# Hybrid decoder block on 8 cores: weight casts cut into small pieces, and three weights loaded one by one

**Profiler page.** How to read it: one execution, slowest core, us unless ns; L and a number is a source line. 1 busy time by engine, 2 the same in 40 slices (tenths; PEclk the granted TensorE clock), 3 DMA queues, 4 the chain that set the end, 5 groups by cost and what they waited for, 6 DMA issues and landing times.

```text
span 1801.2 us, 30290 instructions; the slowest of 8 cores (1765.6 to 1801.2 us)
## 1 busy us (share of the span) xinstructions
PE 1627.1 (90%) x8528; PEld 780.7 (43%) x8528; DVE 1192.3 (66%) x2341; ACT 833.1 (46%) x1695; POOL 538.7 (30%) x784
## 2 busy tenths in 40 slices
PE   3789889698769669999899999999999999999997
PEld 1345435354423224444344444444444444444433
DVE  4465556474753537777797877878778787786763
ACT  3342444154332546666555445454454544544431
POOL 5655515554200000000143333333223333333320
PEclk9778799899889879999999999999999999999999
DMA  7567888647764786566654454555555545453412
GB/s 173 109 138 132 191 165 154 177 147 152 183 163 158 166 189 181 179 175 177 238 161 175 127 189 151 160 186 153 183 158 158 184 151 192 158 150 125 139 71 85
DMA packets 172486, 288.30 MB, mean 160 GB/s; under 512 B 111904, under 2 KB 114080, under 8 KB 171040
## 3 DMA queue, kind: packets, MB, share of 16 engines
q1 hardware_dynamic: 162624, 236.41, 43.0%
q0 software_dynamic: 4512, 31.07, 11.9%
q10 hardware_dynamic: 5184, 18.88, 3.5%
HBM read 241.86 MB, written 61.87 MB: 169 GB/s over the span
## 4 chain that ended last, share of the span: by engine, by line
PE 71%; DMA 12%; DVE 5%; SPq 5%; issue 4%; ACT 2%; DVEq 0%; ACTq 0%; POOLq 0%; POOL 0%
PE pmb L269 69%; DMA t<-t 5%; DMA x<-t 5%; SPq L1118 5%; DMA t<-x 3%; DVE t L804 1%; PE pmb L317 1%; ACT t L516 1%; PE ptb L388 1%; DVE t L761 0%; PE ptb L277 0%; DVE t L766 0%; DVE t L807 0%; ACT t L471 0%; ACT t L482 0%
## 5 line engine op out<-in xcount | busy, mean ns | idle before, releaser
L269 PE MATMUL pmb<-t,t 128*128 128x512 bf16 x6816 | 1525.2, 386 | 108.2 <-DMA t<-t 70.5
L269 PEld LDWEIGHTS pmb<-t,t 128*128 128x128 bf16 x6816 | 672.2, 99 | 932.3 <-issue 199.1
L1023 POOL TENSOR_TENSOR t<-t 128x512 bf16<-128x512 f32 x176 | 231.2, 1313 | 400.7 <-ACT t L554 347.8
L804 DVE SCALAR_TENSOR_TENSOR t<-pmb,t,t 128x511 f32<-128x511 f32 x352 | 261.9, 744 | 105.3 <-POOL t L1015 81.3
L548 ACT ACTIVATE t<-pmb,t 128x512 f32<-128x512 f32 x352 | 274.8, 785 | 77.2 <-PE pmb L269 77.1
L807 DVE SCALAR_TENSOR_TENSOR t<-pmb,t,t 128x510 f32<-128x510 f32 x352 | 263.3, 748 | 38.5 <-DVE t L804 2.3
L766 DVE TENSOR_TENSOR t<-pmb,t 128x512 f32<-128x512 f32 x192 | 130.7, 687 | 155.7 <-PE pmb L269 155.6
L471 ACT ACTIVATE t<-t 128x1024 bf16<-128x1024 f32 x132 | 139.3, 1055 | 188.5 <-DVE t L766 161.3
L1015 POOL TENSOR_TENSOR t<-t,t 128x2 f32<-128x2 f32 x264 | 68.6, 260 | 440.0 <-ACT t L548 372.5
L554 ACT ACTIVATE t<-t 128x512 f32<-128x512 f32 x176 | 110.6, 628 | 73.4 <-DVE t L807 73.2
L547 ACT COPY t<-pmb 128x2 f32<-128x2 f32 x264 | 41.4, 157 | 170.4 <-PE pmb L269 170.1
(11 more groups left out here) (84 smaller groups left out, 908.5 us busy)
## 6 DMA issues: line engine op xcount, KB each, us to landing
t<-wub SPq DMA_DIRECT2D x176, 512.0 KB, 3.8
t<-x SPq DMA_DIRECT2D x128, 512.0 KB, 5.4
x<-t SPq DMA_DIRECT2D x64, 512.0 KB, 3.5
t<-x ACTq DMA_DIRECT2D x32, 512.0 KB, 10.8
out<-t SPq DMA_DIRECT2D x32, 512.0 KB, 5.0
wub<-w_up POOLq DMA_DIRECT2D x4, 2816.0 KB, 31.7
t<-t SPq DMA_DIRECT2D x256, 32.0 KB, 3.8
t<-w_down POOLq DMA_DIRECT2D x1, 5632.0 KB, 42.1
```

Of the source, the lines that this page charges most:

```text
L269: ins = e.matmul(out, lhsT=l, rhs=r, start=(i == 0), stop=(i == n - 1))
L804: e.scalar_tensor_tensor(out=a[:, 1:512], in0=bk[:, 0:511], scalar=vcol(V_FW + ch * 3 + 1), in1=a[:, 1:512], op0=ALU.mult, op1=ALU.add).th ...
L1023: e.tensor_tensor(out=actT[b % 2][:, j, :], in0=aGV[n % NA][:, 0, :], in1=aGV[n % NA][:, 1, :], op=ALU.mult).then_inc(*fgt.ev((b, j)))
```

**Timings so far.**

- time, median of 3 runs (lowest to highest): 1795.95 us (1792.12 to 1797.11)
- the profiled execution's own time: 1802.73 us
- its span, slowest core: 1801.2 us (the other cores 1765.6 to 1796.9)
- TensorE busy: 1627.1 us (90%)
- mean granted TensorE clock, slowest core: 0.950
- issues of the four w_up casts: 120.6 to 292.9 us
- issue of the w_q cast: 432.6 us
- issue of the w_v and the w_o cast: 484.3 and 485.0 us
- issue of the w_down cast: 605.0 us
- TensorE's waits for `DMA t<-t` at 160 to 225, 225 to 282, 282 to 346, 346 to 394 us: 9.0, 1.9, 17.0, none
- the same at 394 to 450, 450 to 515, 515 to 600, 600 to 660 us: 6.0, 14.7, 2.5, 19.4

**Computes.**

```python
for l in range(DEPTH):                               # DEPTH = 1; x: (16, 2048, 1024) float32
    h = rmsnorm(x, norm_mix_g[l])
    u = h @ w_in[l]                                  # 1024 -> 1536
    y_conv = conformer_conv_mixer(u[..., :1024], ...)  # GLU, causal depthwise conv (31 taps), LayerNorm, silu
    y_pool = pooling_mixer(u[..., 1024:], ...)       # trailing means over 2/4/8/16 minus the token, per-group matmul
    x = x + jnp.concatenate([y_conv, y_pool], axis=-1) @ w_out[l]
    h = rmsnorm(x, norm_xattn_g[l])
    mem_n = rmsnorm(mem, norm_mem_g[l])              # 256 memory tokens per sequence
    x = x + memory_cross_attention(h, mem_n, w_q[l], w_kv[l], w_o[l])   # 4 heads of 256
    h = rmsnorm(x, norm_ffn_g[l])
    x = x + conv_ffn(h, w_up[l], ffn_dw_w[l], ffn_dw_b[l], w_down[l])   # 1024 -> 2*2816, conv of 3 taps, silu gate, -> 1024
return rmsnorm(x, norm_final_g)
```

**Modification.**

`w_up` is cast in 22 pieces of 128 rows instead of 4 of 704: one behind each pooling group of blocks 1 to 5 and behind the first two groups of block 6. w_q, formerly issued behind w_k at the last block's pooling, is issued when the last convolution is done; w_v when the keys' matmuls are done; w_o when the first head of `fold_q` is done. `w_down` goes in 11 pieces, one behind every second row tile of attention, the last behind tile 22. The bytes are the same.

```diff
                     e.tensor_tensor(out=plT[b % 2][:, g, :].rearrange("p (a m) -> p a m", a=4), in0=z[:, :, 4:132], in1=u[:, :, 4:132],
                                     op=ALU.subtract).then_inc(*pled.ev((b, g)))
+                    if b and (b - 1) * 4 + g < NFF:
+                        cast_wup((b - 1) * 4 + g)
...
-            def cast_wup(i):
-                e.dma_start(out=dwub[i * 704:(i + 1) * 704], in_=dw_up[i * 704:(i + 1) * 704]).then_inc(*d_wub[i].ev(0, 16))
+            def cast_wup(j):
+                e.dma_start(out=dwub[j * 128:(j + 1) * 128], in_=dw_up[j * 128:(j + 1) * 128]).then_inc(*d_wub[j // 6].ev(0, 16))
...
                         e.dma_start(out=wk[:, :, i * 512:(i + 1) * 512], in_=dw_k[:, :, i * 512:(i + 1) * 512]).then_inc(*d_wk[i].ev(0, 16))
-                    e.dma_start(out=wqt[:], in_=dw_qt).then_inc(*d_wqt.ev(0, 16))
                 halo(it)
                 tree(it)
-                if 1 <= it <= 4:
-                    cast_wup(it - 1)
             e.wait_ge(*m_conv.at((NB - 1, 3)))
+            e.dma_start(out=wqt[:], in_=dw_qt).then_inc(*d_wqt.ev(0, 16))
+            e.wait_ge(*m_k.at(KD - 1))
             e.dma_start(out=wv[:], in_=dw_v).then_inc(*d_wv.ev(0, 16))
+            e.wait_ge(*m_a.at((0, 7)))
             e.dma_start(out=wo[:], in_=dw_o).then_inc(*d_wo.ev(0, 16))
             e.wait_ge(*m_vw.at((1, 7, 1)))
-            e.dma_start(out=wdn[:], in_=dw_down).then_inc(*d_wdn.ev(0, 16))
+            for i in range(NFF // 2):
+                e.wait_ge(*xo.at((2 * i + 2, 1)))
+                e.dma_start(out=wdn[:, 2 * i:2 * i + 2], in_=dw_down[:, 2 * i:2 * i + 2]).then_inc(*d_wdn.ev(0, 16))
...
                 if n < NFF:
-                    e.wait_ge(*d_wub[j * 128 // 704].at(0))
-                    e.wait_ge(*d_wub[(j * 128 + 127) // 704].at(0))
+                    e.wait_ge(*d_wub[j // 6].at(0))
```

**Outcome.** Run time went down by 1.1%.

The changed kernel takes 1767.16 us (median of four, 1766.33 to 1786.66) against 1794.03 us (1787.6 to 1797.11): 26.9 us less. The ratio is 0.9885, 95% interval 0.9838 to 0.9931. The interval leaves 1 out, so it is faster, but by little more than half of the 48 us forecast by the medians, and by less than half by the ratio (0.0115 x 1794 = 21 us).

A forecast was written before the change was run, and what follows sets the result against it. TensorE was taken as full from 650 us, so gains lay in earlier SBUF-to-SBUF waits. Savings of 20, 10, 3 and 15 us less 4 give 44, plus 4 for clock: 48 off, 1748 us, 8 in 10 between 1725 and 1778.

The forecast's parts named there:

- The mechanism: First 650 us: transfers from SBUF to SBUF that TensorE waits for (70.5 us) are slow where a large cast is in flight.
- A piece of w_up: Mixer: one small cast should hold a transfer up by 5.8 us, about a quarter of a large cast's delay.
- The step that failed: Shuffle at 485 us: competes with w_q alone, half the bytes, so about 10 of 14.7 us of wait go.
- The mixer: Up to the last convolution: less waiting in blocks with casts and at 394 to 450 us, perhaps a higher clock.
- 20 us of waits off: Mixer blocks with casts: of 27.9 us of waits (9.0, 1.9, 17.0), 20 go.
- 4 us given back by the two blocks that get casts now: Mixer blocks 5 and 6: they get casts now and lose 4 us.
- 3 us off for w_q's absence: Mixer, 394 to 450 us: w_q is gone from there, so about 3 of 6.0 us of waits go.
- 4 us for the clock: Mixer: fewer gaps may raise the granted clock a little, worth 4 us.
- Attention: Transpose at 613 us: w_down is gone but six w_up tiles load there; about 15 of 19.4 us go.
- from 650 us on the change adds nothing: From 650 us on: TensorE is full and the change adds nothing that it waits for.

**Why the prediction was right in direction and too large.**

**Main cause of the gain.** Large casts held up the transfers that TensorE waits for, and small ones spread over the stage hold them up less. Cutting w_up took 15 to 21 us of TensorE's idle time out of the mixer (with w_up back in four casts it was idle for 103.5 us up to the last convolution, mean of the cores, against 82.2 to 88.2 us in three runs with the pieces). Cutting w_down is worth 14.5 us in its stage (with w_down back in one load, attention's stretch took 259.2 us instead of 244.7). Loading w_q, w_v and w_o later is worth nothing: with those three as before, the kernel took 1766.74 us, at a ratio of 0.9824 to the original, against 1767.16 us and 0.9885 for the change as made. Each of these runs put back the size of the loads and their times together, so what size and spacing do apart from each other was not shown.

**The mechanism: right.** The prediction read the stores of 30 and 32 us and the transpose of 35 us as held up by casts. With w_down whole, a transpose issued 8 us behind it took 32.68 us and landed at 597.82 + 32.68 = 630.5 us; the load itself landed at 589.72 + 39.9 = 629.6 us. With w_down in pieces no transpose of the whole kernel takes more than 10.6 us on the slowest core, or 11.3 us on any. From issue to landing, before and changed, each on its slowest core:

```profile
DMA to landing us min/median/max: 2.8/3.6/34.9
...
DMA to landing us min/median/max: 2.8/4.7/10.6
```

A piece of w_up was priced at 5.8 us, "about a quarter" of a cast, though 512 of 2816 KB is under a fifth; it took 7.7 us to land (median).

**The step that failed: w_q, w_v and w_o.** The prediction took 10 of the 14.7 us of wait in front of the last but one output projection, and that wait did shrink, from 11.8 to 1.2 us on average. What it left out is the next shuffle. It asked whether the later loads would come too late for their own users; they did not. It did not ask what transfers would be in flight beside them at their new times. Released by the first head of the folding of w_q, w_o was issued at 498.06 us, 0.6 us ahead of the last block's 16 shuffle transfers, and these needed 23.14 us to leave the queue. The wait in front of the last projection rose from 2.5 to 15.9 us: 10.6 us won, 13.4 us lost, and the stretch from the last convolution to attention's first exponential 2.8 us longer where 10 us off were forecast. With w_o alone moved behind that shuffle, the transfers left in 11.06 us, the wait was 4.6 us and the stretch 116.6 us instead of 127.1 (124.3 before the change): 7.7 of the 10 us that the sum had counted.

**The mixer: the sum came out, its terms did not.** Forecast were 20 us of waits off, 4 us given back by the two blocks that get casts now, 3 us off for w_q's absence and 4 us for the clock, 23 us in all; the last convolution came 24.3 us earlier in the profiled executions. That agreement is luck. TensorE's waits for transfers from SBUF to SBUF up to there fell from 29.9 to 22.4 us (mean of the cores), by 7.5 us where 19 were forecast, and all its idle time fell by 11.5 us. The other 12.8 us are busy time for the same instructions, where 4 were forecast for the clock. On the slowest core of each kernel (the waits up to 470 us; then, up to the last convolution, busy us of TensorE, its weight loads, VectorE, ScalarE and GpSimd with counts, granted clock, share of the transfer engines, GB/s):

```profile
PE pmb L269 <- DMA t<-t: 33.9, 5, 17.0
0.00:483.50 483.50, 383.74 (x2633) 213.26 (x2634) 269.44 (x447) 191.42 (x328) 232.78 (x293) 0.88 0.73 157
```

```profile
PE pmb L269 <- DMA t<-t: 28.8, 6, 7.1
0.00:458.60 458.60, 367.19 (x2634) 204.53 (x2634) 270.36 (x447) 190.91 (x328) 240.01 (x310) 0.93 0.72 161
```

The granted clock from 100 to 460 us rose from 0.90 to 0.935 (mean of the cores). That the change raised it is not shown: with w_down back in one load, a program that is the changed one up to there, TensorE was idle least of all (82.2 us) and yet its clock was as low as before, with 380.0 us busy, against 364.0 in the changed kernel and 376.8 before.

The waits did not vanish but were evened out: the output projections of successive blocks start 53 to 54 us apart throughout, where they stood 57 to 64 us apart beside large casts and 49 to 50 without. The two waits in the changed kernel where before the first had none and the second 6.03 us:

```profile
365.04 14.35 PE L269 MATMUL pmb<-t,t 128*128 128x512 bf16 x56 [5.47 <-DMA t<-t]
418.80 14.78 PE L269 MATMUL pmb<-t,t 128*128 128x512 bf16 x56 [7.14 <-DMA t<-t]
```

Those blocks together take some 8 us longer than before ((418.80 - 311.00) - (444.28 - 344.68) = 8.2), where 4 were forecast; and the 3 us for w_q's absence did not come, as the second of these waits grew.

**Attention: right, with a small return.** 15 us were forecast, 14.9 came. The wait for the transpose, 17.4 us on average, went entirely, but it was not true that from 650 us on the change adds nothing. The pieces of w_down fill the transfer engines there, as the slowest core of the changed kernel shows (columns as above):

```profile
650.00:700.00 50.00, 46.46 (x250) 21.56 (x249) 33.52 (x131) 30.42 (x72) 1.58 (x3) 1.00 0.90 196
700.00:750.00 50.00, 48.34 (x265) 23.24 (x263) 34.82 (x140) 34.53 (x83) 1.58 (x3) 1.00 0.99 208
```

At a share of 0.90 to 0.99 residual rows come late, and TensorE has gaps where it had none. 17.4 - 14.9 leaves some 2.5 us given back.

**What stays open.** By stage the profiled executions differ by 36.1 us in mean span. The failed step makes 10 + 2.8 = 12.8 us, slightly more than all that this lacks of 48. The timed medians differ by only 26.9 us, and where the other 9 us went is not settled. Part of it is spread: the profiled execution before took 1802.73 us, above that kernel's median, and the profiled execution of the changed kernel has a mean span of 1750.9 us where its four executions average 1755.4. The mean spans of the executions that the ratios use differ by 1785.3 - 1755.4 = 29.9 us, but these two kernels did not run beside each other. As the clock's 12.8 us in the mixer need not come in every execution, the waits there, of which 19 us were forecast and 7.5 went, are the other term that was sized too large.

**A page that bears on it.** The Trainium skill, "DMA: Bandwidth & Descriptors", section "Queues, rings and completion order", says that each DMA engine takes turns between the queues that have work, one packet at a time. By that rule one would expect small transfers of another queue to get through long before a large cast is done. The traces do not show that here: the transpose behind w_down landed within 1 us of it. In the kernel before, on all eight cores, SyncE issued 246 transfers behind a w_up, w_o or w_down cast and at least 5 us ahead of its landing; none landed more than 2.4 us before the cast. The measurement decides for this kernel: transfers behind a large cast are best priced as landing with it or later.

**What to carry to other kernels.**

When a load is put later to get out of one transfer's way, list what the other queues will issue at its new time, not only whether it is early enough for its own user; here w_o went from one shuffle's way into the next one's, which cost 10.5 us. Tie such a load to an event that proves the contended transfer has landed (the first matmul group that reads it), if what lies between covers the load. Cutting a cast into pieces pays where small transfers on the critical path run beside it, and it spreads a part of the same waits over more blocks. Before a stage's forecast is called right, split its gain into idle and busy time and read several cores and executions: here a sum matched while the waits gave less and the clock more.

**What the hardware showed that was not expected.**

- A transfer issued behind a large cast landed when the cast did: shuffle transfers at 485.68 + 26.76 = 512.4 us beside w_o's 484.96 + 27.1 = 512.1 us, a transpose at 613.13 + 34.87 = 648.0 us beside w_down's 605.01 + 42.1 = 647.1 us, both in the kernel before.
- The cast also slows the issue: one of the 16 shuffle issues occupied SyncE's queue for 10.57 us beside w_o, against 0.59 us for most of the others. Beside w_down whole, in the kernel before, two issues of a transpose took 14.94 and 16.94 us, against a median of 1.32 us.
- The granted clock in the mixer differed between cores of one execution. In the kernel before, cores 0, 1, 4 and 5 were busy for 384 to 386 us up to the last convolution and the other four for 367 to 370 us, with the same instructions; from 100 to 460 us their clocks were 0.87 to 0.88 and 0.91 to 0.93. In the changed kernel's profiled execution all eight were busy for 361 to 367 us, at 0.92 to 0.95.
